# In a state-space scan, VectorE adds the two scaled state parts, and one identity product instead of two brings them into PSUM

## The edit

`scale(n)` gets a third instruction: when the second scaled part is written, DVE adds it to the first, SBUF plus SBUF to SBUF, 128x384. `both(n)` waits for that sum, and makes one identity product instead of two. The semaphore of the scaling now counts instructions and not pairs; `from_states(n)` waits for the same point as before (both scalings of group n - 2).

```diff
+        state_part = s.sem("s_state_part")
...
             if n >= 2:
-                pe.wait_ge(*scaled.at(n - 1))
+                pe.wait_ge(*scaled.at(2 * n - 2))
...
             for w in range(2):
-                last = dve.tensor_tensor(heads(y2[n % 2][w][:]), heads(core.bank[:, y0 + 1 + w, 0:384]), over(col("ec", c, NH * w + HG * g, HG), 2, HP), ALU.mult)
-            last.then_inc(*scaled.up())
+                dve.tensor_tensor(heads(y2[n % 2][w][:]), heads(core.bank[:, y0 + 1 + w, 0:384]), over(col("ec", c, NH * w + HG * g, HG), 2, HP), ALU.mult).then_inc(*scaled.up())
+            dve.wait_ge(*scaled.now())
+            dve.tensor_tensor(y2[n % 2][0][:], y2[n % 2][0][:], y2[n % 2][1][:], ALU.add).then_inc(*state_part.up())
...
         def both(n):
-            pe.wait_ge(*scaled.at(n + 1))
-            for w in range(2):
-                last = pe.matmul(core.bank[:, 2 + 3 * (n % 2), 0:384], mats[:, C_ID, :], y2[n % 2][w][:], start=False, stop=w == 1)
-            last.then_inc(*summed.up())
+            pe.wait_ge(*state_part.at(n + 1))
+            pe.matmul(core.bank[:, 2 + 3 * (n % 2), 0:384], mats[:, C_ID, :], y2[n % 2][0][:], start=False, stop=True).then_inc(*summed.up())
```

## The computation

```python
cb = jnp.einsum('bclgn,bcsgn->bgcls', cc, bc)
y_diag = jnp.einsum('bgcls,bgrcls,bcsgrp->bclgrp', cb, lmat, xc)
states = jnp.einsum('bcsgn,bgrcs,bcsgrp->bcgrpn', bc, decay_states, xc)
...
y_off = jnp.einsum('bclgn,bcgrpn,bgrcl->bclgrp', cc, prev_states, jnp.exp(a_cum))
y = (y_diag + y_off).reshape(bsz, length, g, r, p)
```

```python
y = y_f + flip(y_b) + d_skip.astype(f32).reshape(g, r)[:, :, None] * xs
gated = y.reshape(bsz, length, g, r * p) * jax.nn.silu(zs.astype(f32)).reshape(bsz, length, g, r * p)
gated = gated * lax.rsqrt(jnp.mean(gated * gated, axis=-1, keepdims=True) + EPS)
```

## Where the time went without the edit

| | |
|---|---|
| time, 3 runs | median 3037.6 us, lowest 3037.56, highest 3041.16 |
| the profiled execution | 3042.22 us, its span 3040.4 us |
| PE busy, whole span | 2733.2 us (90%) |
| DVE busy, whole span | 2102.0 us (69%) |
| ACT busy, whole span | 1299.9 us (43%) |
| POOL busy, whole span | 778.8 us (26%) |
| the scan's loop | pass 0 begins on PE at 822.93 us, the last gather on DVE at 1035.54 us |

### Profiler output for the unedited kernel

One profiled execution on the slowest core, in us unless ns is written; L12 is line 12 of the kernel. 1 busy time (PEld: TensorE's weight loads), 2 busy tenths in 40 slices (PEclk: granted clock), 3 DMA queues, 4 the chain that ended last, 5 costly groups with the idle time before them and its releaser, 6 DMA issues.

```text
span 3040.4 us, 34889 instructions
## 1 busy us (share of the span) xinstructions
PE 2733.2 (90%) x12924; PEld 2192.4 (72%) x12924; DVE 2102.0 (69%) x2749; ACT 1299.9 (43%) x1908; POOL 778.8 (26%) x392
## 2 busy tenths in 40 slices
PE   6999999979799699889889978979898599999998
PEld 3788776755477588767767866768787578888887
DVE  5589875525589746754625988863655479999997
ACT  3233321110389521132324125656432167777775
POOL 1423220000112100001200025555100135665664
PEclk9999999998799899989999999989999599999999
DMA  6222337633566551255452247330322389999996
GB/s 228 78 72 85 99 123 259 211 137 106 187 222 215 177 202 56 77 125 121 101 132 70 82 114 141 117 100 18 129 104 95 151 315 387 381 382 381 393 379 217
DMA packets 236146, 529.75 MB, mean 174 GB/s; under 512 B 30725, under 2 KB 147573, under 8 KB 219842
## 3 DMA queue, kind: packets, MB, share of 16 engines
q1 hardware_dynamic: 172914, 434.91, 40.8%
q0 software_dynamic: 34832, 65.26, 8.4%
q10 hardware_dynamic: 28224, 27.27, 2.6%
HBM read 449.69 MB, written 95.48 MB: 179 GB/s over the span
## 4 chain that ended last, share of the span: by engine, by line
PE 69%; DVE 15%; ACT 5%; DMA 4%; issue 3%; POOL 3%; SPq 1%; ACTq 0%; DVEq 0%; POOLq 0%; PEldq 0%; another core or an unknown queue 0%
PE banks L144 59%; PE banks L154 5%; DVE c_rows L1547 2%; DVE acc L506 2%; PE banks L1155 1%; ACT s_sums L1105 1%; PE banks L946 1%; DMA s_X<-xtok 1%; DVE a_P L2192 1%; POOL a_P L2216 1%; ACT a_PT L2235 1%; DVE s_M L1121 1%; DVE m_w_low L1650 1%; DVE mod_acc L631 1%; DMA s_sums<-cumT 0%
## 5 line engine op out<-in xcount | busy, mean ns | idle before, releaser
L2695 DVE TENSOR_TENSOR e_low<-e_raw,e_high 128x4096 fp32r<-128x4096 f32 x99 | 437.9, 4425 | 63.8 <-ACT e_high L2689 63.8
L144 PE MATMUL banks<-m_w_low,p_high 128*128 128x512 f32 (+1 forms) x1248 | 383.2, 391 | 13.3 <-DVE m_w_low L1650 13.3
L2689 ACT ACTIVATE e_high<-e_raw 128x4096 fp32r<-128x4096 f32 x99 | 359.5, 3633 | 26.9 <-DVE e_g L2644 26.9
L144 PE MATMUL banks<-h_high,w 128*128 128x512 f32 (+1 forms) x1024 | 297.2, 373 | 9.2 <-POOL w L374 4.4
L506 DVE SCALAR_TENSOR_TENSOR acc<-img,taps,acc 128x1024 f32<-128x1024 f32 x160 | 259.9, 1625 | 60.8 <-ACT acc L484 55.8
L144 PEld LDWEIGHTS banks<-m_w_low,p_high 128*128 128x128 f32 x1248 | 235.1, 195 | 57.8 <-issue 8.7
L144 PE MATMUL banks<-m_w_low,p_low 128*128 128x512 f32 (+1 forms) x624 | 241.6, 387 | 0.0
L144 PEld LDWEIGHTS banks<-h_high,w 128*128 128x128 f32 x1024 | 185.6, 190 | 49.0 <-POOL w L374 4.9
L144 PE MATMUL banks<-e_high,e_xhigh 128*128 128x512 f32 x528 | 211.3, 400 | 7.0 <-issue 5.5
L144 PE MATMUL banks<-e_high,e_xlow 128*128 128x512 f32 x528 | 208.3, 395 | 0.0
L144 PE MATMUL banks<-e_low,e_xhigh 128*128 128x512 f32 x528 | 207.5, 393 | 0.0
(11 more groups left out here) (497 smaller groups left out, 6133.0 us busy)
## 6 DMA issues: line engine op xcount, KB each, us to landing
e_raw<-in_exp_w SPq DMA_DIRECT2D x99, 2048.0 KB, 13.8
s_sums<-cumT SPq DMA_DIRECT2D x32, 768.0 KB, 4.5
w_raw<-in_w_in SPq DMA_DIRECT2D x20, 1024.0 KB, 6.0
s_X<-xtok SPq DMA_DIRECT2D x18, 1024.0 KB, 7.1
p_raw<-in_w_in SPq DMA_DIRECT2D x18, 1024.0 KB, 7.4
w_raw<-in_ada_w SPq DMA_DIRECT2D x12, 1024.0 KB, 5.9
mod_w<-in_ada_w SPq DMA_DIRECT2D x12, 1024.0 KB, 6.6
w_raw<-in_w_ada SPq DMA_DIRECT2D x10, 1024.0 KB, 8.3
```

Of the source, the lines that this page charges most:

```text
L144: last = pe.matmul(out, a, b, start=start and n == 0, stop=stop and n == len(pairs) - 1)
L2689: act.activation(self.high[p % HIGHS][:], self.raw[p % RAWS][:], ACT.Copy).then_inc(*self.high_done.up())
L2695: dve.tensor_tensor(self.low[p % HIGHS][:], self.raw[p % RAWS][:], self.high[p % HIGHS][:].bitcast(F32), ALU.subtract).then_inc(*self.low_ ...
```

## A guess before measuring

PE was taken to bound passes 0 to 7 and the end, DVE with GpSimd's hold-up the rest. Terms -2.4 + 13.0 + 0.3 - 3.0 + 0 - 0.9 = +7.0 us on 3037.6 gave 3044.6 us, range 3039 to 3055.

## On the chip

The edit hardly moved the run time (+0.35%).

The changed kernel takes 3047.4 us (median of 19 runs, 3038.9 to 3052.2); the kernel before, run beside it, 3037.6 us (19 runs, 3030.0 to 3042.1). The ratio is 1.0035, 95% interval 1.0027 to 1.0044: some 10 us slower, between 8 and 13. Forecast were 3044.6 us, +7.0, within 3039 to 3055: the measured time lies in the range, but the interval begins above the forecast itself.

The account below looks back on a forecast made before the run.

Parts of the forecast that it names:

- Two stages: In the scan, PE sets the pace in passes 0 to 7 (-2.4 us there), then DVE, about 27 us a chunk.
- The sum: DVE's 22 new sums behind `scale` of groups 8 to 29: 0.59 us each, +13.0 us, plus 0.3 for GpSimd's hold-up.
- Waits that go: In the DVE-bound stretch, 3.0 us of DVE's waits at PE's full clock vanish as PE's passes shorten: -3.0 us.
- The clock: PE gaps of 3 to 4 us before passes 8 to 24 may halve its clock; waits stay 3.0 us: 0, bounds -3.0 to +8.
- Rival B: Each of five long gaps drops PE to 1.2 GHz and nothing hides DVE's wait: +15, 3052.6 us; chance 0.24.
- The end: At the last gather, two identity products fewer (-1.3) and one sum more leave a gain of 0.9 us.
- A: PE is the bound everywhere, so the dropped product saves 20.7 us over 32 passes: 3016.9 us; chance 0.03.
- C: No clock penalty: the two stalls never meet in one pass and PE is always ahead: +4.0, 3041.6 us; chance 0.20.
- D: The sum is free on DVE, hidden under GpSimd's hold: -6.3, 3031.3 us; chance 0.03.

Follow-up runs that it names:

- E5: The kernel before, with GpSimd's two multiplications left out in chunks 2 to 7: 3025.8 us, ratio 0.9966.
- e6: The changed kernel, with GpSimd's two multiplications left out in chunks 2 to 7: 3028.0 us, ratio 0.9973 to the kernel before.
- e7: The changed kernel, with four 384-column products that nothing reads in PE's gap before passes 8 to 28: 3048.2 us, ratio 1.0046 to the kernel before.
- e2: The kernel before with one identity product instead of two and no sum, backward state part left out: 3033.1 us, ratio 0.9998.
- e9: The kernel before with one identity product, no sum, and unread products in PE's gap before passes 8 to 28: 3028.4 us, ratio 0.9985.
- e1: The changed kernel with its sum written to an unread buffer and both identity products kept: 3052.8 us, ratio 1.0060 to the kernel before.

## Review

### Why the prediction was right, point by point

The mechanism held: early passes gain, DVE pays for the sum in the rest, and the balance is a loss. The forecast was +7.0, the loss 8 to 13 us, so terms of the sum (the waits that go, and the end, above all) were put too low, by 3 us or so together. That the first pair of profiles differed by 6.2 us, close to the forecast, is luck: the profile before had the accident in it.

*Two stages.* Right. In passes 0 to 6 PE sets the pace: pass 7's masks come 56.0 us after the first ones, against 58.2 to 58.4 (-2.4 forecast, -2.2 to -2.4 measured). Behind them DVE does: 143.1 us busy of 145.7. E5 and e6 show that this is the cause and not only an accompaniment: when DVE's chunk is brought under ACT's, the cost of the change all but goes. One number of the working is off: 24.3 us of hold-up were divided by five chunks (4.9), but that stretch holds eleven multiplications, five and a half chunks' worth. In exactly five chunks it is 21.5 to 22.6 us, 4.3 to 4.5 a chunk. Nothing of the +7.0 hangs on it.

*The sum.* Right: the instruction takes 0.558 us, and it adds 0.58 to the way from one scaling to what follows (851.79 to 853.31 us is 1.52, against 0.94 before), where 0.59 were put. An estimate from the cycle table of the Trainium skill ("VectorE: DVE Perf Modes", section on the TRN2 errata) would have made it 65 ns shorter than a sum out of PSUM; it measured 558 ns beside 554, so the measurement decides against that difference here. What the Trainium skill says in "SBUF — State Buffer" (section "Who interferes with whom"), that a VectorE instruction with two SBUF inputs contends with a GpSimd instruction that reads SBUF, is borne out: twice the sum met a multiplication of GpSimd and was held up (the changed kernel, DVE):

```profile
818.92 2.81 DVE L1146 TENSOR_TENSOR s_y<-s_y 128x384 f32<-128x384 f32 x1
1023.02 2.66 DVE L1146 TENSOR_TENSOR s_y<-s_y 128x384 f32<-128x384 f32 x1
```

In the five chunks the hold-up is 22.4 us ((1.237 - 0.949) x 40 + (1.092 - 0.549) x 20) against 21.5 in the second profile of the kernel before: 0.9 more, where 0.3 were put. Over all profiles it is 21.5 to 22.6 before and 22.4 to 22.9 after, so a growth of this size is not clear; that it did not shrink is.

*Waits that go.* Mis-sized. -3.0 was taken from the first profile, and another 3.0 was held to stay. In the second profile the kernel before waits for PE 2.0 us in chunks 2 to 6, and the changed kernel 0.5: -1.5. Both of the larger numbers came from the accident in chunk 5, whose effects (a gap, the half clock, PE behind afterwards) were read as the kernel's habit. The sum was made against an execution that was 3.5 to 5.5 us slower in the scan than its like. The third profile has 2.1 us of waits in place of 2.0.

*The clock.* Right in the mechanism: gaps of 2.5 to 3.3 us in front of passes 8, 12, 16, 20 and 24, and the clock falls behind each (4.5 to 5.4 us for the twelve products). Its price in those chunks of the changed kernel is 1 us at most (e7). GpSimd's hold-up of the state's decay falls into the same pass (2.65 us at 877.70 in pass 8), which is the reason that the prediction gave; that it is the reason was not tested by itself. Rival B, +15, is out. What was not seen is that this price is a good part of the gain where DVE is not made slower (e2, e9).

*The end.* Mis-sized. With the two sums that were in the 13.0 (1.2), the forecast for the third window is 1.2 - 0.9 = +0.3 us. It is 27.9 us against 25.2 and, in the third profile, 26.2: +2.7 and +1.7. Four sums stand in it, at 0.58 each 2.3 us, and the waits for PE fell by 0.7 only. The last gather no longer waits for PE at all (1.5 before), but `scale` waits 2.1 instead of 1.3: `within_chunk` of pass 29 stands behind a gap of 1.38 us, and its twelve products take 4.39 us (the changed kernel, DVE and then PE):

```profile
1035.13 1.02 DVE L1144 TENSOR_TENSOR s_y<-banks,s_ec 128x384 f32<-128x384 f32 x2 [0.79 <-PE banks L1135]
1040.21 1.02 DVE L1144 TENSOR_TENSOR s_y<-banks,s_ec 128x384 f32<-128x384 f32 x2 [1.27 <-PE banks L1135]
...
1028.03 4.39 PE L1157 MATMUL banks<-s_X,s_M 128*128 128x64 f32 x24 [1.38 <-DVE s_y L1168]
```

That is read from the trace; no filling was put in front of that pass, so the share of the clock is not shown. The one us more against the second profile is GpSimd's last multiplication: it holds up the sum by 2.1 us in the changed kernel (the line at 1023.02 above), and in the kernel before, by the moment at which the store lands, the gate by 1.05 us (second profile) or `weights` by 2.1 (third):

```profile
1016.89 2.80 DVE L1203 TENSOR_TENSOR s_y<-s_y,s_z 128x1536 f32<-128x1536 f32 x1
...
1014.44 3.94 DVE L1121 TENSOR_TENSOR s_M<-s_M,s_cb 128x768 f32<-128x768 f32 x2
```

*Together:* against the second profile -2.4 in the first window, +11.3 in the second (20 sums 11.7, hold-up 0.9, waits -1.5, and 0.2 over) and +2.7 in the third, +11.7; against the third profile -2.2, +10.1 and +1.7, +9.6; and 10 by the medians. The forecast was -2.4, +9.1 and +0.3. It fell short by some 3 us, in the second window by the waits taken from a disturbed execution, and at the end.

*Rivals.* A (-20.7) is out: e2 takes away the product without the sum and gains 4 us at most. C (+4.0) is out, since the ratio's interval begins at 8 us. D (-6.3), the sum hidden under GpSimd's hold, is out by the time, and the hold-up did not shrink.

*Open:* how often the accident comes in each kernel; why e1 is 7 to 8 us and not 4 above the changed kernel; and what makes the rest of the program vary by up to 8 us between profiles.

### What to carry to other kernels

Moving work from the matrix engine to the vector engine pays only in passes where the vector engine has time to spare, and the time for which another engine holds it up counts as its own work: here 22 us of instructions and some 4.5 us of hold-up made a chunk of 27, against 24.5 on TensorE. Before a sum is made against one profile, look whether one of its repeated chunks stands out (32.3 us among 26 to 27): take such a chunk as an accident, and size the terms from its neighbours or from a second profile. And on a matrix engine that is just behind the bound, freed time can turn into gaps and a lower clock, and bring little or nothing.

### What the runs showed of the hardware

- The clock of TensorE can eat a saving: with one product less, idle for 1.93 us instead of 0.6 to 1.35 in front of a pass, it ran the next twelve products in 4.8 us instead of 2.8, VectorE waited 5.8 us for it in five chunks, and the time did not fall (ratio 0.9998). With products that nobody reads in the gap the waits were 0.7 us and the ratio 0.9985; the intervals of the two overlap.
- The length of a gap alone does not tell whether the clock falls. Behind 1.05 us it fell for part of a pass in the kernel with the pieces (pass 16 took 3.34 us, chunk 4 at 0.94). In the third profile of the kernel before a gap of 1.34 us left the twelve products of pass 16 at 2.86 us, and one of 1.35 us in front of pass 24 was followed by 4.11 us, with a granted clock of 0.63 from 986.5 to 990.5:

```profile
932.74 2.86 PE L1155 MATMUL banks<-s_X,s_M 128*128 128x64 f32 x24 [1.34 <-DVE s_y L1168]
...
986.20 4.11 PE L1155 MATMUL banks<-s_X,s_M 128*128 128x64 f32 x24 [1.35 <-DVE s_y L1168]
```

- VectorE and GpSimd do not meet at semaphores only. With GpSimd's multiplications of chunks 2 to 7 left out, `weights` falls from a mean of 1381 to 952 ns in chunks 2 to 6, and the kernel before is 10 us faster (ratio 0.9966).
- Cutting GpSimd's 128x1536 multiplication in four did not make room for VectorE in proportion: GpSimd was busy 8.5 us a chunk instead of 6.4, and VectorE was held up 17.6 us over five chunks instead of 21.5.
